# A stick-breaking attention stage: sigmoids by the pair of heads, scan in place in SBUF, and another share-out of copies

## The chip, the cores and the metric

The kernel runs on one core of a Trainium2 chip. The metric is the device time of one execution in microseconds (us). Below, TensorE is also called PE, VectorE DVE, ScalarE ACT and GpSimd POOL, as the profile calls them; SP is the queue that issues most transfers.

## The reference

One decoder block over 2048 positions of width 1024. The change touches one stage of it, the stick-breaking attention with 8 heads of 64:

```
def stick_breaking_attention(q, k, v):
    ...
        logits = jnp.einsum('bqhd,bkhd->bhqk', qi, k, preferred_element_type=jnp.float32) * scale
        mask = key_pos[None, :] < q_pos[:, None]
        log_beta = jax.nn.log_sigmoid(logits)
        log_1m_beta = jnp.where(mask, jax.nn.log_sigmoid(-logits), 0.0)
        after = lax.cumsum(log_1m_beta, axis=3, reverse=True) - log_1m_beta
        w = jnp.where(mask, jnp.exp(log_beta + after), 0.0)
        return jnp.einsum('bhqk,bkhd->bqhd', w.astype(v.dtype), v)
```

A weight is thus sigmoid(z) of its own score times the product of sigmoid(-z) over all later keys that the query may see. The kernel computes it so: two sigmoids of each score, a running product from the last key to the first, and one multiplication.

## The kernel before

The program runs its stages one behind the other: input projection, state-space scan, attention, mix, cross attention, MLP. In the attention (`stick_breaking`, from about 605 to 1050 us) there are four steps of two heads (a = 0 and 1). In a step the 16 blocks of 128 queries are taken in order; block i needs i+1 tiles of 128 keys, cut into units of one to four tiles (128 to 512 columns), the unit with the last keys first. A **slot** is one unit of one head, so slots 2p and 2p+1 are the two heads of one unit: **pair** p. There are 320 slots, 160 pairs: 80 pairs 512 wide, 68 of 384, 8 of 256, 4 of 128.

A slot m goes through the engines so:

- PE `score(m)` (L839, L840, and L842 for the mask on the diagonal): scores into a PSUM buffer `z_ps`, of which there are five.
- ACT `sigmoids(m)`: sigmoid(z) into `on` (L749, SBUF), then sigmoid(-z) in place in `z_ps` (L750).
- DVE `scan(m)` (L784): running product of `z_ps`, from the right, into `left` (SBUF). It first waits until the block that last used this `left` buffer is weighed.
- POOL (L736): `w` = `on` times `left` shifted by one.
- PE `turn(m)` (L854): transposes the tiles of `w` into one of two PSUM banks `wt_ps`. As no unit has more than four tiles, a slot is one group of transposes, and slot m uses bank m % 2.
- ACT or DVE `copies(m)` (L758, L795): the bank out to `wt`. ACT takes two of three slots, DVE the third (`by_act`).
- PE `gather` (L873): every two slots, the product with v; DVE copies the result out (L806).

Each engine runs these in an order fixed by lags. The loops that set it:

```
            for m in range(N + ACT_LAG):
                if m < N:
                    sigmoids(m)
                if m >= ACT_LAG:
                    copies(m - ACT_LAG)
...
            for m in range(N + GATHER_LAG):
                if m + LEAD < N:
                    score(m + LEAD)
                if TURN_LAG <= m < N + TURN_LAG:
                    turn(m - TURN_LAG)
                if m > GATHER_LAG and (m - GATHER_LAG) % 2:
                    gather(m - GATHER_LAG - 1)
```

with LEAD 4, TURN_LAG 3, ACT_LAG 7 and GATHER_LAG 7. So in PE's round m stand score(m+4), turn(m-3) and, in even rounds, the gather of slots m-8 and m-7. In `turn`, slot g waits for the copy of slot g-2, which frees its bank (`wait_copied(pe, g - 2)`).

Of the kernel before, what the change touches and what calls it, by code (L numbers as in the profile page):

```python
# [582 lines left out]
def stick_breaking(nc, q_dram, k_dram, v_dram, yt_dram, ahead):  # L583
# [7 lines left out]
    SLOTS = [(s, a, *u) for s in range(STEPS) for u in UNITS for a in range(2)]  # L591
    N = len(SLOTS)
    PER_STEP = N // STEPS
    ZS, ONS, WS, WTS = 5, 6, 6, 8
    LEAD, TURN_LAG, ACT_LAG, DVE_LAG, GATHER_LAG, Y_LAG = 4, 3, 7, 5, 7, 9
    with ExitStack() as ctx:
        def sb(name, shape, dt=F32):
# [9 lines left out]
        ident16 = sb("ident16", [P, P], BF16)  # L607
        never16 = sb("never16", [P, P], BF16)
        yt = sb("yt", [P, 4, BANK])
        on = [sb(f"on{b}", [P, WIDE]) for b in range(ONS)]  # L610
        left = [[sb(f"left{a}{b}", [P, SEQ + 1]) for b in range(2)] for a in range(2)]
        w = [sb(f"w{b}", [P, WIDE]) for b in range(WS)]
        wt = [sb(f"wt{b}", [P, WIDE // P, P]) for b in range(WTS)]
        one = sb("one", [P, 1])
        z_ps = [ctx.enter_context(nc.psum_tensor(f"a_ps_z{b}", [P, WIDE], F32)) for b in range(ZS)]
        wt_ps = [ctx.enter_context(nc.psum_tensor(f"a_ps_wt{b}", [P, BANK], F32)) for b in range(2)]
        y_ps = ctx.enter_context(nc.psum_tensor("a_ps_y", [P, BANK], F32))

        ahead_loaded = sem("ahead_loaded")
        constants = sem("constants")  # L620
# [17 lines left out]
        groups = [(m, t0, min(4, (s[4] - s[3]) // P - t0)) for m, s in enumerate(SLOTS)  # L638
                  for t0 in range(0, (s[4] - s[3]) // P, 4)]
        first_group = [next(i for i, g in enumerate(groups) if g[0] == m) for m in range(N)] + [len(groups)]  # L640
        by_act = [g % 3 != 2 for g in range(len(groups))]
        acts_before = [sum(by_act[:g]) for g in range(len(groups) + 1)]
        blocks_of = [s * BLOCKS + i for s, a, i, *_ in SLOTS]
        final_slot = [max(m for m in range(N) if blocks_of[m] == n) for n in range(STEPS * BLOCKS)]
# [74 lines left out]
        @block.gpsimd  # L719
        def _(pool):  # L720
            fill_identity(pool, ident[:, :], constants)
            pool.wait_ge(constants, 2)
            pool.tensor_copy(ident16[:, :], ident[:, :]).then_inc(constants, 1)
            pool.memset(never16[:, :], 0.0).then_inc(constants, 1)
            pool.wait_ge(constants, 4)

            pool.affine_select(out=never16[:, :], in_=never16[:, :], compare_op=ALU.is_gt, fill=-1e30, base=0,
                               pattern=[[-1, P]], channel_multiplier=1).then_inc(constants, 1)

            for m, (s, a, i, k0, k1, first, last) in enumerate(SLOTS):  # L730
                at = SEQ - (i + 1) * P
                pool.wait_ge(scanned, m + 1)
                pool.wait_ge(sig_on, m + 1)
                if m >= WS:
                    pool.wait_ge(turned, first_group[m - WS + 1])
                pool.tensor_tensor(w[m % WS][:, 0:k1 - k0], on[m % ONS][:, 0:k1 - k0],  # L736
                                   left[a][i % 2][:, at + k0 + 1:at + k1 + 1], ALU.mult).then_inc(weighed, 1)

        @block.scalar
        def _(act):  # L740
            load_begin(act, 1, slice(0, BANK), begin_loaded[1], begin_loaded[1])

            def sigmoids(m):
                s, a, i, k0, k1, first, last = SLOTS[m]
                z = z_ps[m % ZS][:, 0:k1 - k0]
                act.wait_ge(scored, m + 1)
                if m >= ONS:
                    act.wait_ge(weighed, m - ONS + 1)
                act.activation(on[m % ONS][:, 0:k1 - k0], z, ACT.Sigmoid, scale=SCALE).then_inc(sig_on, 1)  # L749
                act.activation(z, z, ACT.Sigmoid, scale=-SCALE).then_inc(sig_off, 1)  # L750

            def copies(m):
                for g in range(first_group[m], first_group[m + 1]):
                    if by_act[g]:
                        _, t0, n = groups[g]
                        act.wait_ge(turned, g + 1)
                        wait_gathered(act, m - WTS + 1)
                        act.activation(wt[m % WTS][:, t0:t0 + n, :], wt_ps[g % 2][:, 0:n * P].rearrange("p (t q) -> p t q", q=P),  # L758
                                       ACT.Copy).then_inc(copied_a, 1)

            for m in range(N + ACT_LAG):
                if m < N:
                    sigmoids(m)
                if m >= ACT_LAG:
                    copies(m - ACT_LAG)

        @block.vector
        def _(dve):
            for a in range(2):
                for b in range(2):  # L770
                    dve.memset(left[a][b][:, SEQ:SEQ + 1], 1.0).then_inc(ones_ready, 1)
            dve.memset(one[:, :], 1.0).then_inc(ones_ready, 1)
            dve.wait_ge(ones_ready, 5)

            def scan(m):
                s, a, i, k0, k1, first, last = SLOTS[m]
                at = SEQ - (i + 1) * P
                dve.wait_ge(sig_off, m + 1)
                if blocks_of[m] >= 2:

                    dve.wait_ge(weighed, final_slot[blocks_of[m] - 2] + 1)
                if not first:
                    wait(dve, scanned, m - 1)
                dve.tensor_tensor_scan(left[a][i % 2][:, at + k0:at + k1][:, ::-1], z_ps[m % ZS][:, 0:k1 - k0][:, ::-1],  # L784
                                       one[:, 0:1].to_broadcast([P, k1 - k0]),
                                       1.0 if first else left[a][i % 2][:, at + k1:at + k1 + 1],
                                       ALU.mult, ALU.bypass).then_inc(scanned, 1)

            def copies(m):
                for g in range(first_group[m], first_group[m + 1]):  # L790
                    if not by_act[g]:
                        _, t0, n = groups[g]
                        dve.wait_ge(turned, g + 1)
                        wait_gathered(dve, m - WTS + 1)
                        dve.tensor_copy(wt[m % WTS][:, t0:t0 + n, :],  # L795
                                        wt_ps[g % 2][:, 0:n * P].rearrange("p (t q) -> p t q", q=P)
                                        ).then_inc(copied_d, 1)

            def copy_y(m):
                s, a, i, k0, k1, first, last = SLOTS[m]  # L800
                if last and a == 1 and i % 2:
                    part = i // 4
                    two = slice((i % 4 - 1) * P, (i % 4 + 1) * P)
                    wait_gathered(dve, m + 1)
                    wait(dve, y_stored[part], s * DMA)
                    dve.tensor_copy(yt[:, part, two], y_ps[:, 0:2 * P]).then_inc(y_copied, 1)  # L806

            for m in range(N + Y_LAG):
                if m >= Y_LAG:
                    copy_y(m - Y_LAG)  # L810
                if DVE_LAG <= m < N + DVE_LAG:
                    copies(m - DVE_LAG)
                if m < N:
                    scan(m)

        @block.tensor
        def _(pe):
            pe.wait_ge(constants, 5)

            def score(m):  # L820

                s, a, i, k0, k1, first, last = SLOTS[m]
                if s == 0 and i == 0:
                    pe.wait_ge(begin_loaded[a], 5 * DMA)
                elif i == (BANK // P if s == 0 else 0) or i == BLOCKS // 2 and first:
                    half = i // (BLOCKS // 2)
                    pe.wait_ge(q_loaded[half], (s + 1) * 2 * DMA)
                    pe.wait_ge(k_loaded[half], (s + 1) * 8 * DMA)
                wait(pe, scanned, m - ZS + 1)
                c0 = k0  # L830
                while c0 < k1:
                    c1 = min(c0 + BANK - (c0 - k0) % BANK, k1, (c0 // HALF + 1) * HALF)
                    r = (2 * s + c0 // HALF) % 3
                    cols = slice(c0 % HALF, c0 % HALF + c1 - c0)
                    out = z_ps[m % ZS][:, c0 - k0:c1 - k0]
                    diagonal = first and c1 == k1
                    opens = (c0 - k0) % BANK == 0
                    closes = c1 == k1 or (c1 - k0) % BANK == 0
                    pe.matmul(out, q2[a][:, i * P:(i + 1) * P], k2_hi[a][r][:, cols], start=opens, stop=False)  # L839
                    mm = pe.matmul(out, q2[a][:, i * P:(i + 1) * P], k2_lo[a][r][:, cols], start=False, stop=closes and not diagonal)  # L840
                    if diagonal:
                        mm = pe.matmul(z_ps[m % ZS][:, k1 - P - k0:k1 - k0], ident16[:, :], never16[:, :],  # L842
                                       start=False, stop=True)
                    c0 = c1
                mm.then_inc(scored, 1)
# [2490 lines left out]
```

## Time and profile before

| | us |
|---|---|
| median of 3 runs | 2905.58 (2902.11 to 2909.76) |
| the profiled execution, its time | 2907.81 |
| its span from first to last instruction | 2905.0 |
| PE busy in the span | 2723.0 |
| DVE busy | 1841.8 |
| ACT busy | 1370.7 |
| POOL busy | 926.1 |
| the attention, 610 to 1045 us | 435 |
| in it: PE, DVE, ACT, POOL busy | 432.0, 389.1, 382.8, 303.4 |

The time of an execution lies some 3 us above its span. Busy is the union of an engine's records; a PE record runs from a matmul's start to its modelled end, and the next one starts before that end, so a busy PE may still be held up inside.

### The profile page before, as it was taken

To read this page: it belongs to the slowest core of one execution; us is meant where nothing else is said; L and a number is where in the kernel's file an instruction comes from. 1 tells how busy PE (TensorE), PEld (TensorE's weight loads), DVE (VectorE), ACT (ScalarE), POOL (GpSimd) and SP (SyncE) were. 2 spreads that over 40 slices of the span, in tenths; PEclk is the share of its full clock that TensorE was granted. 3 is DMA by queue.
4 is the path that set the end of the run, shared out by engine and by line. 5 is a ranking of instruction groups with operands and counts; after the bars stand their busy time and mean duration, and the time that the engine had idled before them with its cause. 6 is when DMAs were issued, how large, how long until landed. Compare 5 with 4: busy or idle time off the path is not lost. (4 is left out here: it accounts for less than half of the span.)

```text
span 2905.0 us, 43685 instructions
## 1 busy us (share of the span) xinstructions
PE 2723.0 (94%) x14835; PEld 2231.9 (77%) x14835; DVE 1841.8 (63%) x2821; ACT 1370.7 (47%) x2508; POOL 926.1 (32%) x839
## 2 busy tenths in 40 slices
PE   6999977879999989987999899999999999999998
PEld 5888864657777768876888688877888787878787
DVE  5343339868998975546666755565556758484853
ACT  4222224758888863313344455555555424242421
POOL 0010100747676732300000132333332444444442
PEclk9999988989999999998999999999999999999999
DMA  5433345273323133342323243234444465656554
GB/s 175 108 81 93 82 133 76 61 193 92 81 66 91 46 106 102 108 151 81 102 92 117 100 145 123 99 109 150 164 145 141 112 156 115 154 101 171 101 114 85
DMA packets 291145, 328.23 MB, mean 113 GB/s; under 512 B 113817, under 2 KB 220321, under 8 KB 290721
## 3 DMA queue, kind: packets, MB, share of 16 engines
q1 hardware_dynamic: 276704, 291.96, 33.9%
q0 software_dynamic: 13824, 33.56, 7.9%
q8 instruction: 83, 1.36, 0.2%
q10 hardware_dynamic: 464, 0.79, 0.1%
q14 instruction: 70, 0.57, 0.1%
HBM read 206.57 MB, written 126.88 MB: 115 GB/s over the span
## 5 line engine op out<-in xcount | busy, mean ns | idle before, releaser
L3253 PE MATMUL f_ps_bank<-f_big,h_wv 128*128 128x512 f32 x1280 | 503.4, 393 | 25.6 <-DVE f_big L3099 16.2
L3254 PE MATMUL f_ps_bank<-f_big,h_wv 128*128 128x512 f32 x1280 | 500.7, 391 | 0.0
L3255 PE MATMUL f_ps_bank<-f_big,h_wv 128*128 128x512 f32 x1280 | 500.7, 391 | 0.0
L736 POOL TENSOR_TENSOR a_w<-a_on,a_left 128x512 f32<-128x512 f32 (+3 forms) x320 | 304.7, 957 | 141.9 <-DVE a_left L784 128.8
L2996 ACT ACTIVATE h_wv<-h_w_sum 128x512 fp32r<-128x512 f32 x252 | 159.0, 632 | 350.5 <-PE f_ps_bank L3255 349.6
L2939 POOL TENSOR_TENSOR h_w_sum<-h_w_raw 128x512 f32<-128x512 f32 x63 | 90.6, 1439 | 733.4 <-DMA h_w_raw<-in_w_up 443.4
L3253 PEld LDWEIGHTS f_ps_bank<-f_big,h_wv 128*128 128x128 f32 x1280 | 241.8, 189 | 83.2 <-issue 26.2
L3255 PEld LDWEIGHTS f_ps_bank<-f_big,h_wv 128*128 128x128 f32 x1280 | 241.8, 189 | 51.0
L3254 PEld LDWEIGHTS f_ps_bank<-f_big,h_wv 128*128 128x128 f32 x1280 | 242.0, 189 | 49.4
L3095 DVE TENSOR_TENSOR h_wv<-h_w_raw,h_wv 128x512 fp32r<-128x512 f32 x189 | 169.8, 899 | 157.5 <-ACT h_wv L2996 157.4
L2996 ACT ACTIVATE h_wv<-h_w_raw 128x512 fp32r<-128x512 f32 x189 | 118.9, 630 | 195.5 <-PE f_ps_bank L3255 179.2
L3253 PE MATMUL f_ps_bank<-h_hv_first,h_wv 128*128 128x512 f32 x512 | 200.8, 392 | 9.8 <-DVE f_u L3215 3.9
L784 DVE TENSOR_TENSOR_SCAN a_left<-a_ps_z,a_left,a_one 128x384 f32<-128x384 f32 (+2 forms) x192 | 202.7, 1097 | 0.0
L3254 PE MATMUL f_ps_bank<-h_hv_first,h_wv 128*128 128x512 f32 x512 | 200.0, 391 | 0.0
L3255 PE MATMUL f_ps_bank<-h_hv_first,h_wv 128*128 128x512 f32 x512 | 199.9, 390 | 0.0
L749 ACT ACTIVATE a_on<-a_ps_z 128x512 f32<-128x512 f32 (+3 forms) x320 | 171.2, 535 | 56.9 <-PE a_ps_z L842 34.4
L3095 DVE TENSOR_TENSOR h_wv<-h_w_sum,h_wv 128x512 fp32r<-128x512 f32 x252 | 182.9, 726 | 4.6 <-ACT h_wv L2996 0.8
L750 ACT ACTIVATE a_ps_z<-a_ps_z 128x512 f32<-128x512 f32 (+3 forms) x320 | 172.3, 538 | 0.0
L854 PE MATMUL a_ps_wt<-a_ident,a_w 128*128 128x128 f32 x1088 | 172.0, 274 | 0.2 <-DVE a_wt L795 0.2
L839 PE MATMUL a_ps_z<-a_k_hi,a_q 128*128 128x512 f32 (+3 forms) x368 | 154.8, 427 | 17.8 <-DMA a_k_lo<-k 15.0
L515 PE MATMUL p_acc<-p_w_hi,p_ht_hi 128*128 128x512 f32 x384 | 153.2, 399 | 3.6 <-DVE p_w_lo L422 3.6
L308 POOL TENSOR_TENSOR p_qn<-p_qn,p_gq_row 128x512 f32<-128x512 f32 x32 | 41.1, 1295 | 355.9 <-DVE p_qn L440 355.8
(401 smaller groups left out, 6226.6 us busy)
## 6 DMA issues: line engine op xcount, KB each, us to landing
h_w_raw<-in_w_up SPq DMA_DIRECT2D x32, 1024.0 KB, 6.8
a<-h_xr SPq DMA_DIRECT2D x128, 256.0 KB, 3.4
h_w_raw<-a SPq DMA_DIRECT2D x32, 1024.0 KB, 5.2
h_raw<-in_w_down SPq DMA_DIRECT2D x32, 512.0 KB, 6.6
out<-h_xr POOLq DMA_DIRECT2D x64, 256.0 KB, 4.8
out<-h_xr POOLq DMA_DIRECT2D x32, 512.0 KB, 5.6
p_xt<-in_x SPq DMA_DIRECT2D x16, 512.0 KB, 4.6
q<-p_raw SPq DMA_DIRECT2D x64, 128.0 KB, 2.5
```

Source lines behind the costliest of these rows:

```text
L515: pe.matmul(out, ht_hi[b][:, k, rows], w_hi[:, k, cols], start=(k == 0), stop=False)
L736: pool.tensor_tensor(w[m % WS][:, 0:k1 - k0], on[m % ONS][:, 0:k1 - k0], left[a][i % 2][:, at + k0 + 1:at + k1 + 1], ALU.mult).then_inc(we ...
L749: act.activation(on[m % ONS][:, 0:k1 - k0], z, ACT.Sigmoid, scale=SCALE).then_inc(sig_on, 1)
L750: act.activation(z, z, ACT.Sigmoid, scale=-SCALE).then_inc(sig_off, 1)
L784: dve.tensor_tensor_scan(left[a][i % 2][:, at + k0:at + k1][:, ::-1], z_ps[m % ZS][:, 0:k1 - k0][:, ::-1], one[:, 0:1].to_broadcast([P, k1 ...
L839: pe.matmul(out, q2[a][:, i * P:(i + 1) * P], k2_hi[a][r][:, cols], start=opens, stop=False)
L854: mm = pe.transpose(wt_ps[g % 2][:, t * P:(t + 1) * P], w[m % WS][:, (t0 + t) * P:(t0 + t + 1) * P], ident[:, :])
L2996: act.activation(wv(i, 0), W_SRC[i], ACT.Copy).then_inc(w_high.sem, 1)
L3095: dve.tensor_tensor(wv(i, 1), W_SRC[i], wv(i, 0).bitcast(F32), ALU.subtract).then_inc(w_low.sem, 1)
L3253: pe.matmul(o, wv(i, 0)[:, k, :], hv(i, 0)[:, k, :], start=(k == 0), stop=False)
L3254: pe.matmul(o, wv(i, 0)[:, k, :], hv(i, 1)[:, k, :], start=False, stop=False)
L3255: mm = pe.matmul(o, wv(i, 1)[:, k, :], hv(i, 0)[:, k, :], start=False, stop=(k == KH - 1))
```

## The change

Four edits in the attention, and nothing elsewhere:

1. Scores of a pair go into one double-width PSUM buffer `z_ps` of two banks, of which there are two (four banks in place of five). ACT takes sigmoid(z) of both heads in one instruction, and sigmoid(-z) of both in another; both wait for the scores of both slots. `score` waits for the sigmoids of the pair that last used its buffer, where it waited for a scan.
2. sigmoid(-z) goes to `left` in SBUF, and the scan runs in place there. The wait for the block that last used `left` moves from DVE's scan to ACT's second sigmoid.
3. The scan's `one` lies in PSUM, in the eighth bank.
4. ACT takes five of six copies, DVE the sixth (slots g with g % 6 = 5).

The core of the diff:

```
-    ZS, ONS, WS, WTS = 5, 6, 6, 8
+    ZS, ONS, WS, WTS = 2, 3, 6, 8
...
-        by_act = [g % 3 != 2 for g in range(len(groups))]
+        by_act = [g % 6 != 5 for g in range(len(groups))]
...
-                act.wait_ge(scored, m + 1)
-                if m >= ONS:
-                    act.wait_ge(weighed, m - ONS + 1)
-                act.activation(on[m % ONS][:, 0:k1 - k0], z, ACT.Sigmoid, scale=SCALE).then_inc(sig_on, 1)
-                act.activation(z, z, ACT.Sigmoid, scale=-SCALE).then_inc(sig_off, 1)
+                act.wait_ge(scored, 2 * pair + 2)
+                wait(act, weighed, 2 * (pair - ONS + 1))
+                act.activation(on[pair % ONS][:, :, 0:k1 - k0], z, ACT.Sigmoid, scale=SCALE).then_inc(sig_on, 1)
+                if blocks_of[2 * pair] >= 2:
+                    act.wait_ge(weighed, final_slot[blocks_of[2 * pair] - 2] + 1)
+                act.activation(left[i % 2][:, :, at + k0:at + k1], z, ACT.Sigmoid, scale=-SCALE).then_inc(sig_off, 1)
...
             for m in range(N + ACT_LAG):
-                if m < N:
-                    sigmoids(m)
+                if m < N and m % 2 == 0:
+                    sigmoids(m // 2)
                 if m >= ACT_LAG:
                     copies(m - ACT_LAG)
...
-                dve.wait_ge(sig_off, m + 1)
-                if blocks_of[m] >= 2:
-
-                    dve.wait_ge(weighed, final_slot[blocks_of[m] - 2] + 1)
+                dve.wait_ge(sig_off, m // 2 + 1)
...
-                wait(pe, scanned, m - ZS + 1)
+                wait(pe, sig_off, m // 2 - ZS + 1)
```

ACT's order at the first copies of the stage. Before, the sigmoids of slots 7 to 10 (`on` 1 to 4) with the copies of slots 0 and 1 (`wt0`, `wt1`) between them:

```order
278 L749 ACTIVATE a_on1<-a_ps_z2 128x512
279 L750 ACTIVATE a_ps_z2<-a_ps_z2 128x512
280 L758 ACTIVATE a_wt0<-a_ps_wt0 128x128
281 L749 ACTIVATE a_on2<-a_ps_z3 128x384
282 L750 ACTIVATE a_ps_z3<-a_ps_z3 128x384
283 L758 ACTIVATE a_wt1<-a_ps_wt1 128x128
284 L749 ACTIVATE a_on3<-a_ps_z4 128x384
285 L750 ACTIVATE a_ps_z4<-a_ps_z4 128x384
```

And with the change, pairs 3 to 6 (`on` 0, 1, 2, 0) and the copies of slots 0 to 4:

```order
270 L749 ACTIVATE a_on0<-a_ps_z1 128x1024
271 L752 ACTIVATE a_left1<-a_ps_z1 128x2x512
272 L760 ACTIVATE a_wt0<-a_ps_wt0 128x128
273 L749 ACTIVATE a_on1<-a_ps_z0 128x2x384
274 L752 ACTIVATE a_left0<-a_ps_z0 128x2x384
275 L760 ACTIVATE a_wt1<-a_ps_wt1 128x128
276 L760 ACTIVATE a_wt2<-a_ps_wt0 128x256
277 L749 ACTIVATE a_on2<-a_ps_z1 128x2x256
278 L752 ACTIVATE a_left0<-a_ps_z1 128x2x256
279 L760 ACTIVATE a_wt3<-a_ps_wt1 128x256
280 L760 ACTIVATE a_wt4<-a_ps_wt0 128x384
```

The copy of slot 1 stood ahead of the sigmoids of slot 9; now it stands behind both sigmoids of the pair of slots 8 and 9.

PE's order at the same place, before: from turn(1) over score(9), turn(2) and score(10) to turn(3).

```order
1212 L854 MATMUL a_ps_wt1<-a_ident,a_w1 128x128
1213 L839 MATMUL a_ps_z4<-a_k2_hi10,a_q2_1 128x384
1214 L840 MATMUL a_ps_z4<-a_k2_lo10,a_q2_1 128x384
1215 L842 MATMUL a_ps_z4<-a_never16,a_ident16 128x128
1216 L854 MATMUL a_ps_wt0<-a_ident,a_w2 128x128 x2
1217 L839 MATMUL a_ps_z0<-a_k2_hi00,a_q2_0 128x256
1218 L840 MATMUL a_ps_z0<-a_k2_lo00,a_q2_0 128x256
1219 L854 MATMUL a_ps_wt1<-a_ident,a_w3 128x128 x2
```

With the change:

```order
1212 L853 MATMUL a_ps_wt1<-a_ident,a_w1 128x128
1213 L838 MATMUL a_ps_z0<-a_k2_hi10,a_q2_1 128x384
1214 L839 MATMUL a_ps_z0<-a_k2_lo10,a_q2_1 128x384
1215 L841 MATMUL a_ps_z0<-a_never16,a_ident16 128x128
1216 L853 MATMUL a_ps_wt0<-a_ident,a_w2 128x128 x2
1217 L838 MATMUL a_ps_z1<-a_k2_hi00,a_q2_0 128x256
1218 L839 MATMUL a_ps_z1<-a_k2_lo00,a_q2_0 128x256
1219 L853 MATMUL a_ps_wt1<-a_ident,a_w3 128x128 x2
```

PE's work and its order stay; only the score buffers are others.

## Rows read from the trace of the kernel before

**Rows 1.** The page: PE's busy us, share of the span, instructions.

```profile
PE 2723.0 (94%) x14835; PEld 2231.9 (77%) x14835; DVE 1841.8 (63%) x2821; ACT 1370.7 (47%) x2508; POOL 926.1 (32%) x839
```

**Rows 2.** Stretch 610 to 1045: PE, PEld, DVE, ACT, POOL busy; clock; DMA share; GB/s.

```profile
610.00:1045.00 435.00, 431.99 (x4044) 341.18 (x4044) 389.06 (x456) 382.76 (x849) 303.35 (x319) 0.99 0.34 87
```

**Rows 3.** Waits, 610 to 1048 us: who waited for whom, us, times, longest.

```profile
ACT a_on L749 <- PE a_ps_z L842: 28.5, 54, 2.6
PEld a_ps_y L873 <- issue: 25.2, 150, 0.2
PEld a_ps_z L842 <- issue: 23.8, 96, 0.5
...
PEld a_ps_z L839 <- DVE a_left L784: 6.0, 35, 0.2
...
PE a_ps_wt L854 <- DVE a_wt L795: 0.2, 1, 0.2
```

**Rows 4.** Timeline of PE: start us, length us, what.

```profile
658.44 0.49 PE L854 MATMUL a_ps_wt<-a_ident,a_w 128*128 128x128 f32 x3
658.69 0.42 PE L839 MATMUL a_ps_z<-a_k_hi,a_q 128*128 128x384 f32 x1
658.95 0.34 PE L840 MATMUL a_ps_z<-a_k_lo,a_q 128*128 128x384 f32 x1
659.12 0.49 PE L854 MATMUL a_ps_wt<-a_ident,a_w 128*128 128x128 f32 x3
...
666.35 0.39 PE L840 MATMUL a_ps_z<-a_k_lo,a_q 128*128 128x512 f32 x1
666.58 0.60 PE L854 MATMUL a_ps_wt<-a_ident,a_w 128*128 128x128 f32 x4
666.94 0.48 PE L839 MATMUL a_ps_z<-a_k_hi,a_q 128*128 128x512 f32 x1
667.26 0.39 PE L840 MATMUL a_ps_z<-a_k_lo,a_q 128*128 128x512 f32 x1
667.49 0.60 PE L854 MATMUL a_ps_wt<-a_ident,a_w 128*128 128x128 f32 x4
```

**Rows 5.** Timeline of ACT in the same stretch, with the idle time before a row.

```profile
655.83 0.60 ACT L749 ACTIVATE a_on<-a_ps_z 128x512 f32<-128x512 f32 x1 [0.71 <-PE a_ps_z L842]
656.32 0.59 ACT L750 ACTIVATE a_ps_z<-a_ps_z 128x512 f32<-128x512 f32 x1
656.84 0.59 ACT L758 ACTIVATE a_wt<-a_ps_wt 128x512 f32<-128x512 f32 x1
...
661.01 0.49 ACT L749 ACTIVATE a_on<-a_ps_z 128x384 f32<-128x384 f32 x1
661.40 0.48 ACT L750 ACTIVATE a_ps_z<-a_ps_z 128x384 f32<-128x384 f32 x1
661.80 0.48 ACT L758 ACTIVATE a_wt<-a_ps_wt 128x384 f32<-128x384 f32 x1
```

**Rows 6.** Groups by shape: count, busy us, mean ns, idle us before.

```profile
L784 DVE TENSOR_TENSOR_SCAN a_left<-a_ps_z,a_left,a_one 128x512 f32<-128x512 f32 x80 | 98.0, 1264 | 0.0
L750 ACT ACTIVATE a_ps_z<-a_ps_z 128x512 f32<-128x512 f32 x160 | 96.6, 604 | 0.0
L749 ACT ACTIVATE a_on<-a_ps_z 128x512 f32<-128x512 f32 x160 | 96.0, 600 | 25.4 <-PE a_ps_z L842 17.2 <-PE a_ps_z L840 7.2
...
L749 ACT ACTIVATE a_on<-a_ps_z 128x384 f32<-128x384 f32 x136 | 66.9, 492 | 20.6 <-PE a_ps_z L840 11.5 <-PE a_ps_z L842 7.4
```

**Rows 7.** As rows 2, two stretches of the stage ahead.

```profile
474.00:478.00 4.00, 2.62 (x16) 1.67 (x16) 3.96 (x3) 4.00 (x13) 0.00 (x0) 1.00 1.18 135
478.00:482.00 4.00, 1.84 (x10) 1.34 (x11) 3.59 (x24) 3.42 (x11) 0.00 (x0) 0.97 0.86 274
```

**Rows 8.** Timeline of PE at the attention's start, at the lower clock.

```profile
613.89 0.78 PE L839 MATMUL a_ps_z<-a_k_hi,a_q 128*128 128x512 f32 x1
614.46 0.60 PE L840 MATMUL a_ps_z<-a_k_lo,a_q 128*128 128x512 f32 x1
```

More of the change, by code:

```diff
@@ L609, in stick_breaking @@
         yt = sb("yt", [P, 4, BANK])
-        on = [sb(f"on{b}", [P, WIDE]) for b in range(ONS)]
-        left = [[sb(f"left{a}{b}", [P, SEQ + 1]) for b in range(2)] for a in range(2)]
+        on = [sb(f"on{b}", [P, 2, WIDE]) for b in range(ONS)]
+        left = [sb(f"left{b}", [P, 2, SEQ + 1]) for b in range(2)]
         w = [sb(f"w{b}", [P, WIDE]) for b in range(WS)]
         wt = [sb(f"wt{b}", [P, WIDE // P, P]) for b in range(WTS)]
-        one = sb("one", [P, 1])
-        z_ps = [ctx.enter_context(nc.psum_tensor(f"a_ps_z{b}", [P, WIDE], F32)) for b in range(ZS)]
+        z_ps = [ctx.enter_context(nc.psum_tensor(f"a_ps_z{b}", [P, 2, WIDE], F32)) for b in range(ZS)]
         wt_ps = [ctx.enter_context(nc.psum_tensor(f"a_ps_wt{b}", [P, BANK], F32)) for b in range(2)]
         y_ps = ctx.enter_context(nc.psum_tensor("a_ps_y", [P, BANK], F32))
+        one = ctx.enter_context(nc.psum_tensor("a_ps_one", [P, BANK], F32))
         ahead_loaded = sem("ahead_loaded")
@@ L732, in _ @@
                 pool.wait_ge(scanned, m + 1)
-                pool.wait_ge(sig_on, m + 1)
+                pool.wait_ge(sig_on, m // 2 + 1)
                 if m >= WS:
                     pool.wait_ge(turned, first_group[m - WS + 1])
-                pool.tensor_tensor(w[m % WS][:, 0:k1 - k0], on[m % ONS][:, 0:k1 - k0],
-                                   left[a][i % 2][:, at + k0 + 1:at + k1 + 1], ALU.mult).then_inc(weighed, 1)
+                pool.tensor_tensor(w[m % WS][:, 0:k1 - k0], on[m // 2 % ONS][:, a, 0:k1 - k0],
+                                   left[i % 2][:, a, at + k0 + 1:at + k1 + 1], ALU.mult).then_inc(weighed, 1)
         @block.scalar
@@ L741, in _, with sigmoids @@
             load_begin(act, 1, slice(0, BANK), begin_loaded[1], begin_loaded[1])
-            def sigmoids(m):
-                s, a, i, k0, k1, first, last = SLOTS[m]
-                z = z_ps[m % ZS][:, 0:k1 - k0]
-                act.wait_ge(scored, m + 1)
-                if m >= ONS:
-                    act.wait_ge(weighed, m - ONS + 1)
-                act.activation(on[m % ONS][:, 0:k1 - k0], z, ACT.Sigmoid, scale=SCALE).then_inc(sig_on, 1)
-                act.activation(z, z, ACT.Sigmoid, scale=-SCALE).then_inc(sig_off, 1)
+            def sigmoids(pair):
+                s, a, i, k0, k1, first, last = SLOTS[2 * pair]
+                z = z_ps[pair % ZS][:, :, 0:k1 - k0]
+                at = SEQ - (i + 1) * P
+                act.wait_ge(scored, 2 * pair + 2)
[4 more added lines that the diff above has]
+                act.activation(left[i % 2][:, :, at + k0:at + k1], z, ACT.Sigmoid, scale=-SCALE).then_inc(sig_off, 1)
             def copies(m):
@@ L770, in _ @@
                 for b in range(2):
-                    dve.memset(left[a][b][:, SEQ:SEQ + 1], 1.0).then_inc(ones_ready, 1)
-            dve.memset(one[:, :], 1.0).then_inc(ones_ready, 1)
+                    dve.memset(left[b][:, a, SEQ:SEQ + 1], 1.0).then_inc(ones_ready, 1)
+            dve.memset(one[:, 0:1], 1.0).then_inc(ones_ready, 1)
             dve.wait_ge(ones_ready, 5)
@@ L777, in scan @@
                 at = SEQ - (i + 1) * P
-                dve.wait_ge(sig_off, m + 1)
-                if blocks_of[m] >= 2:
-                    dve.wait_ge(weighed, final_slot[blocks_of[m] - 2] + 1)
+                dve.wait_ge(sig_off, m // 2 + 1)
                 if not first:
                     wait(dve, scanned, m - 1)
-                dve.tensor_tensor_scan(left[a][i % 2][:, at + k0:at + k1][:, ::-1], z_ps[m % ZS][:, 0:k1 - k0][:, ::-1],
-                                       one[:, 0:1].to_broadcast([P, k1 - k0]),
-                                       1.0 if first else left[a][i % 2][:, at + k1:at + k1 + 1],
+                part = left[i % 2][:, a, at + k0:at + k1][:, ::-1]
+                dve.tensor_tensor_scan(part, part, one[:, 0:1].to_broadcast([P, k1 - k0]),
+                                       1.0 if first else left[i % 2][:, a, at + k1:at + k1 + 1],
                                        ALU.mult, ALU.bypass).then_inc(scanned, 1)
@@ L834, in score @@
                     cols = slice(c0 % HALF, c0 % HALF + c1 - c0)
-                    out = z_ps[m % ZS][:, c0 - k0:c1 - k0]
+                    out = z_ps[m // 2 % ZS][:, a, c0 - k0:c1 - k0]
                     diagonal = first and c1 == k1
@@ L841, in score @@
                     if diagonal:
-                        mm = pe.matmul(z_ps[m % ZS][:, k1 - P - k0:k1 - k0], ident16[:, :], never16[:, :],
+                        mm = pe.matmul(z_ps[m // 2 % ZS][:, a, k1 - P - k0:k1 - k0], ident16[:, :], never16[:, :],
                                        start=False, stop=True)
```

## The prediction

> **What bounds the kernel now.** I began with the page's busy times: PE is busy 94% of the span [rows 1], so a change that leaves PE's work alone gains only where PE waits. Next, the busy times of the attention alone. In 435 us PE is busy 432, DVE 389, ACT 383, POOL 303 [rows 2]: PE is full, but DVE and ACT have only a tenth left each. A busy PE can hide waits, since its ends are modelled, so the third view is the waits. PE and its weight loads wait 6.0 us for scans and 0.2 us for a copy; the rest is "issue", 25 and 24 us in the two largest rows, in steps of some 0.2 us, which no other engine ends [rows 3]. ACT, for its part, waits 28.5 us for scores in one row [rows 3]. The reader should see that ACT waits for PE here and not the other way: PE sets the pace and is itself fed just in time. What the change can give is therefore about 6 us; what it can cost is whatever new wait it puts before PE. PE's own order does not change.
>
> **What PE waits for, before.** Take turn(g), which needs the copy of slot g-2. Let its round be even (g odd): the copy of the odd slot g-2. Before, ACT ran it behind the sigmoids of slot g+5, that is behind the scores that PE made two rounds earlier. For the first such place, turn(3) needs the copy of slot 1, behind the sigmoids of slot 8; PE made score(8) before turn(1). All of turn(1), score(9), turn(2), score(10) lie between, and ACT needs two sigmoids and a copy. It is in time.
>
> **What the change does to that.** The copy of slot 1 now stands behind both sigmoids of the pair 8/9, and these wait for score(9). Between the end of score(9) and turn(3) PE has just turn(2) and score(10). In that gap ACT must start, do two instructions of double width, and do the copy. This repeats in every even round. I work it out for full pairs.
>
> *PE's side, 512 wide.* The last score matmul starts at 666.35 and lasts 0.39, so it ends at 666.74; the turn that needs the copy starts at 667.49 [rows 4]: 0.75 us.
> *ACT's side.* Start to start, a 512-wide sigmoid(z) takes 0.49 us and sigmoid(-z) 0.52; the copy lasts 0.59 or 0.60 [rows 5]. From 384 to 512 columns a sigmoid's mean grows from 492 to 600 ns [rows 6], 0.108 us for 128 columns, so 512 more cost 0.43. The two wide ones take 0.92 and 0.95. With the copy's 0.60 and two handovers between engines at 0.04 each (my guess) the copy is there 2.55 us after the score's end.
> PE is late by 2.55 - 0.75 = **1.80 us**.
>
> *384 wide.* PE: turn(2) and score(10) start 0.25 and 0.43 us apart (658.44, 658.69, 659.12), and the score's record ends 0.17 behind the turn's start (658.95 + 0.34 against 659.12) [rows 4], so 0.25 + 0.43 - 0.17 = 0.51. ACT: 0.39 and 0.40 start to start [rows 5], each 0.32 longer for 384 more columns: 0.71 and 0.72, a copy of 0.48, handovers 0.08: 1.99. Late by **1.48 us**. For the 12 narrower pairs I take 1.1.
>
> *How often.* The copy in question is that of an odd slot. DVE has the slots with g % 6 = 5, one odd slot in three; there ACT's queue is not in the way, and DVE does the copy ahead of a scan, long before. So two pairs in three are late. (With the old share-out, g % 3 = 2, it would be one odd slot in three too: edit 4 neither makes nor mends this.) Sum: 80 x 1.80 + 68 x 1.48 + 12 x 1.1 = 144 + 101 + 13 = 258; two thirds are 172, less some 3 for the three pairs at the stage's end that no score follows: **169 us**.
>
> Does a late turn leave PE a reserve for the next round? No: the next pair's sigmoids wait for a score that stands behind this turn and the gather on PE. The two hold each other, so the loss comes again each time.
>
> **The other edits.** *ACT's load.* Two instructions fewer per pair, and a sixth more copies: about even, and ACT will idle. Nothing. *Scores' buffers.* score(m+4) waits for the sigmoids of the pair of slot m, which come ahead of the late copy in ACT's queue, and whose scores were made two to three rounds before. Hidden while the copy is late; if it were not, this has about one round's slack. *DVE.* Scans from SBUF instead of PSUM: the trace has no such scan. The bounds are nothing and the POOL lock case below; I take the present 1264 ns for 512 [rows 6]. DVE has at most its present 389 us of work [rows 2] in a stage that grows to 435 + 169 = 604: room for each of the 320 scans to be 0.67 us longer. Fewer copies on DVE give nothing, as DVE is not waited for. *The wait for weighed on ACT's second sigmoid.* It bites where the block between has one unit, in the first five blocks of each step: 16 places. Behind it stand the sigmoid and the late copy, so PE would pay. In the stretched pace POOL has over a pair's time; I take nothing, at most 16 x 1 us. *After the stage* all starts later by the same amount; PE's work there, 94% of it, is unchanged, and transfers issued ahead have more time.
>
> The sigmoid(-z) now writes SBUF. The rows show sigmoid(z) into SBUF at 600 ns and sigmoid(-z) into PSUM at 604 [rows 6]: no difference, so I add none. The Trainium skill (ScalarE: Activation LUTs, "Step-by-step: what each stage is for") says that ScalarE writes faster to PSUM than to SBUF, which speaks against this edit. By the rows the sum stays at 169; by the rule it would be larger by whatever the SBUF write costs more, 107 times. The trace does not bear the rule out at this size.
>
> **Rivals.**
> *The clock falls.* PE will stand idle 1.8 us in each late pair. In the stage ahead the clock stayed full at 2.62 of 4 us busy, and dropped out of a stretch with 1.84 of 4 [rows 7]. PE's work is 432/160 = 2.7 us per pair [rows 2] and a late pair lasts 258/160 = 1.6 us longer: 63% busy, near the first. Against: within one wait it is worse than the mean. At the lower clock a 512-wide score pair of matmuls is 0.57 us apart in place of 0.32 (613.89 to 614.46, 666.94 to 667.26) [rows 4, 8], roughly double. If a fifth of PE's 432 us fell, 86 us more: about 3160.
> *PE does not wait there (the rival of the other side).* If ACT's copy of the odd slot met its turn in time, only the gain would be left: the 6 us of waits for scans and copies, at best also half of the 49 us of issue [rows 3]. That is 2899 down to 2875. It decides if two wide sigmoids and a copy take under 0.75 us; one wide sigmoid alone is longer by the rows. So this needs an error in my reading of the order, not another duration.
> *The change does nothing measurable.* The same, with the gain eaten by the wait for weighed: 2900 to 2912.
> *Scan and POOL in each other's way.* If each scan in SBUF were held by a whole POOL multiplication, 303/320 = 0.95 us, DVE would have 389 + 303 = 692 us of work [rows 2] and be the bound, 88 us beyond the 604: 3163. The scan now has one operand in SBUF and one in PSUM, as before; unlikely.
>
> **How the numbers follow.** The profiled execution took 2907.8 us, 2.2 above the median; 2905.6 + 169 gives 3075. The bounds of the main case: without handovers and with copies at start-to-start 0.48 the 512 case is 1.60, the sum 150: 3055. With whole records in place of start to start (2 x 1.03 + 0.60 + 0.1 = 2.76) it is 2.01, the sum about 192, and 16 more for the weighed wait: 3114. Chances: forecast 0.80 (its own range 3045 to 3115); clock 0.07; scan and POOL 0.05; in time, with gain 0.03; nothing measurable 0.05. The range 3040 to 3130 takes the forecast, most of the scan case and the clock's beginning. Within 0.3% (9 us) is what this kernel's measurement can tell from no change: faster 0.03, same 0.05, slower 0.92.
>
> **What the profile will show.** If right: "PE a_ps_wt" (the turn's line) waiting for "ACT a_wt" some 105 times, longest about 1.8 us, 150 to 180 us in sum, and PE busy in the attention falls from 99% to about 72%; ACT's wait for scores grows past 150 us; the stage lasts near 600 us, the rest stays within 5 us. The wide sigmoid reads 1.03 us. Each step has its sign: if the copy waits for something else, the waits' releaser changes (DVE: the scan case). If the waits are there but the loss is larger, look at the clock. It is wrong altogether if PE's waits for copies stay under 10 us.

## The result, and the profile after

The changed kernel takes 3092.27 us (median; 3089.21 to 3101.42) against 2905.86 before: a ratio of 1.0648, 95% interval 1.0628 to 1.0668, or 186 us more. Forecast was 3075. The profiled execution of the changed kernel took 3101.42 us, 9 above the median, and that of the kernel before 2907.81; so a difference between the two profiles is some 7 us larger than between the medians.

The page's busy times, which answer to [rows 1]:

```profile
PE 2777.3 (90%) x14835; PEld 2256.5 (73%) x14835; DVE 1823.5 (59%) x2768; ACT 1369.1 (44%) x2241; POOL 925.5 (30%) x839
```

ACT has 267 instructions fewer and is as busy as before. The whole difference lies in the attention. Its busy times (PE, PEld, DVE, ACT, POOL, then clock, DMA share, GB/s), from its first matmul to its last, before and after:

```profile
608.00:1051.00 443.00, 439.05 (x4128) 347.53 (x4128) 390.89 (x458) 384.92 (x854) 304.66 (x320) 0.99 0.34 87
```

```profile
608.00:1246.00 638.00, 490.62 (x4128) 369.50 (x4128) 369.03 (x405) 383.57 (x587) 303.91 (x320) 0.94 0.24 60
```

443 us have become 638, and the rest of the span is 2905.0 - 443 = 2462 before and 3099.0 - 638 = 2461 after. PE has the same 4128 matmuls in the stage, and is idle for 147 us of it, against 4 before. Its granted clock is lower too: 0.94 in place of 0.99. Read in slices of 10 us, with two levels, full (2.4 GHz) and half (1.2 GHz), 82 us of the stage ran at the lower one, against 13 before.

One late turn, in the timelines of PE and ACT (start us, length us, what, idle time before). The pair's last score is the row at 837.53; it ends at 837.92.

```profile
837.53 0.39 PE L839 MATMUL a_ps_z<-a_k_lo,a_q 128*128 128x512 f32 x1
837.76 0.49 PE L853 MATMUL a_ps_wt<-a_ident,a_w 128*128 128x128 f32 x3
838.01 0.42 PE L838 MATMUL a_ps_z<-a_k_hi,a_q 128*128 128x384 f32 x1
838.26 0.34 PE L839 MATMUL a_ps_z<-a_k_lo,a_q 128*128 128x384 f32 x1
840.49 0.75 PE L853 MATMUL a_ps_wt<-a_ident,a_w 128*128 128x128 f32 x3 [1.89 <-issue]
841.17 1.55 PE L872 MATMUL a_ps_y<-a_wt,a_v 128*64 128x128 f32 x12
842.65 0.69 PE L838 MATMUL a_ps_z<-a_k_hi,a_q 128*128 128x384 f32 x1
843.13 0.53 PE L839 MATMUL a_ps_z<-a_k_lo,a_q 128*128 128x384 f32 x1
```

```profile
837.96 1.02 ACT L749 ACTIVATE a_on<-a_ps_z 128x1024 f32<-128x1024 f32 x1 [1.74 <-PE a_ps_z L839]
838.88 1.02 ACT L752 ACTIVATE a_left<-a_ps_z 128x1024 f32<-128x1024 f32 x1
839.79 0.99 ACT L760 ACTIVATE a_wt<-a_ps_wt 128x512 f32<-128x512 f32 x2
843.69 0.81 ACT L749 ACTIVATE a_on<-a_ps_z 128x768 f32<-128x768 f32 x1 [2.92 <-PE a_ps_z L839]
```

ACT waits 1.74 us for the score, starts 0.04 after its end, takes 0.92 and 0.91 for the two wide sigmoids, and then does the first of its two copies. With the 0.60 of [rows 5] this one ends at 840.39, an estimate; PE's turn starts at 840.49, 2.57 us after the score's end. Then PE works and ACT waits 2.92 us. The two engines take turns. The rows from 841.17 on also show the lower clock: 12 gather matmuls in 1.55 us (0.88 at full clock, for instance at 836.39), the score's two matmuls 0.48 apart (0.25 at 838.01).

The waits of the stage, which answer to [rows 3] (who waited for whom: us, times, longest):

```profile
POOL a_w L736 <- DVE a_left L784: 275.4, 111, 10.6
ACT a_on L749 <- PE a_ps_z L839: 143.1, 91, 3.5
...
ACT a_on L749 <- PE a_ps_z L841: 110.0, 64, 6.3
...
PE a_ps_wt L853 <- issue: 80.3, 59, 2.0
...
PE a_ps_wt L853 <- POOL a_w L736: 60.0, 43, 1.9
...
PE a_ps_wt L853 <- ACT a_wt L760: 1.0, 1, 1.0
```

PE idles 141.3 us in 103 places, all before a turn. The names are a trap. The turn waits for two things, its weights from POOL and the copy from ACT. The profile puts 59 waits down to "issue", 43 to POOL and one to ACT. In the late turn above POOL had ended its multiplication long before:

```profile
836.68 2.20 POOL L736 TENSOR_TENSOR a_w<-a_on,a_left 128x512 f32<-128x512 f32 x2 [1.30 <-DVE a_left L784]
```

That is 838.88, 1.6 us ahead of the turn. The engine whose work ends just ahead of the wait's end is ACT. That the copy is what the turns wait for is shown by the runs below, not by these names.

### The profile page after: what moved, and what is told of

The parts are those of the page before. It is cut to its first block and busy times, and to the rows that moved or that the text cites. A ratio compares the mean times of both kernels' runs of the same rounds, so it can differ in the third digit from the quotient of the medians.

```text
span 3099.0 us, 43083 instructions
## 1 busy us (share of the span) xinstructions
PE 2777.3 (90%) x14835; PEld 2256.5 (73%) x14835; DVE 1823.5 (59%) x2768; ACT 1369.1 (44%) x2241; POOL 925.5 (30%) x839
## 5 line engine op out<-in xcount | busy, mean ns | idle before, releaser
L784 DVE TENSOR_TENSOR_SCAN a_left<-a_left,a_ps_one 128x512 f32<-128x512 f32 (+3 forms) x320 | 330.2, 1080 | 67.6 <-ACT a_left L752 67.5
L853 PE MATMUL a_ps_wt<-a_ident,a_w 128*128 128x128 f32 x1088 | 186.0, 290 | 141.9 <-issue 80.3
L853 PEld LDWEIGHTS a_ps_wt<-a_ident,a_w 128*128 128x128 f32 x1088 | 131.0, 148 | 179.4 <-issue 99.8
L749 ACT ACTIVATE a_on<-a_ps_z 128x1024 f32<-128x1024 f32 (+3 forms) x160 | 143.7, 898 | 253.3 <-PE a_ps_z L839 143.1
L838 PE MATMUL a_ps_z<-a_k_hi,a_q 128*128 128x512 f32 (+3 forms) x368 | 162.7, 448 | 19.1 <-DMA a_k_lo<-k 14.8
L872 PE MATMUL a_ps_y<-a_wt,a_v 128*64 128x128 f32 x2176 | 162.6, 291 | 0.0
```

Source lines behind the costliest of these rows:

```text
L749: act.activation(on[pair % ONS][:, :, 0:k1 - k0], z, ACT.Sigmoid, scale=SCALE).then_inc(sig_on, 1)
L784: dve.tensor_tensor_scan(part, part, one[:, 0:1].to_broadcast([P, k1 - k0]), 1.0 if first else left[i % 2][:, a, at + k1:at + k1 + 1], ALU ...
L853: mm = pe.transpose(wt_ps[g % 2][:, t * P:(t + 1) * P], w[m % WS][:, (t0 + t) * P:(t0 + t + 1) * P], ident[:, :])
L872: mm = pe.matmul(y_ps[a * HEAD:(a + 1) * HEAD, i % 2 * P:(i % 2 + 1) * P], v[a][(2 * s + half) % 3][:, cols], wt[(m + a) % WTS][:, t, :], ...
```

## The experiments

Each ratio is to the kernel before as timed beside that run; its medians there are 2906.01, 2906.23 and 2907.09 us.

### The copy ahead of the sigmoids

```
             for m in range(N + ACT_LAG):
-                if m < N and m % 2 == 0:
-                    sigmoids(m // 2)
-                if m >= ACT_LAG:
-                    copies(m - ACT_LAG)
+                pair_due = m < N and m % 2 == 0
+                if pair_due and m >= ACT_LAG:
+                    copies(m - ACT_LAG)
+                if pair_due:
+                    sigmoids(m // 2)
+                if not pair_due and m >= ACT_LAG:
+                    copies(m - ACT_LAG)
```

> The change, but in even rounds ScalarE's copy of the odd slot stands ahead of the pair's two sigmoids instead of behind them; nothing else differs. Queue theory (the turn waits for a copy that stands behind sigmoids that wait for the newest score): the loss goes, 2900 to 2915 us, attention about 442 us, TensorE idle before turns under 10 us. Rival, the two double score buffers or the double-width sigmoids themselves hold TensorE up: stays above 3050 us. Rival, the scan in SBUF and GpSimd hinder each other: also stays, with scans longer than 1.3 us.

Measured: 2912.53 us, ratio to before 1.0018 (1.0009 to 1.0028). In every second round one copy of ACT moved ahead of two sigmoids, and 180 of the 186 us are gone. The attention:

```profile
608.00:1061.00 453.00, 445.10 (x4128) 346.71 (x4128) 366.46 (x405) 380.20 (x587) 304.25 (x320) 0.99 0.33 85
```

453 us, 11 longer than the 442 expected. The double buffers, the wide sigmoids and the scan in SBUF are all still there, so none of them made the big loss by itself: it took the copy's place behind the wide sigmoids.

### Which slots' copies: all odd ones on DVE, or all on ACT

```
-        by_act = [g % 6 != 5 for g in range(len(groups))]
+        by_act = [g % 2 == 0 for g in range(len(groups))]
```

> The change with another share-out: VectorE takes the copies of all odd slots, ScalarE of all even ones (160 each). Queue theory: no turn is late, since only odd slots' copies on ScalarE were; VectorE's work rises to some 450 us and bounds the attention, 2910 to 2930 us. Rival, ScalarE's load or the double-width instructions as such: the same time as the next run, which has the same number of copies on each engine.

The mirror has `g % 2 == 1`.

> The mirror of the run before: ScalarE takes the copies of all odd slots, VectorE of all even ones (160 each). Queue theory: the turn is late in every even round, not in two of three, so one and a half times the loss of the change: 2906 + 1.5 x 186 = 3185, between 3160 and 3210 us. Rival, ScalarE's load: same as the run before, below the change's 3092 since ScalarE has 107 copies fewer.

Measured: 2916.39 us (ratio 1.0032, 1.0019 to 1.0044) and 3184.87 us (1.0948, 1.0925 to 1.0971). Both give each engine 160 copies; only which ones differs, and 268 us hang on it. The mirror came within 1 us of one and a half times the change's loss; both losses include a part from the lower clock, 0.92 over the mirror's stage and 0.94 over the change's. Its largest waits before turns:

```profile
PEld a_ps_wt L853 <- issue: 199.5, 126, 2.2
PE a_ps_wt L853 <- issue: 169.9, 125, 1.9
```

In the first run I had expected DVE to become the bound at some 450 us of work; it was busy 402.74 us of 435:

```profile
610.00:1045.00 435.00, 428.37 (x3955) 332.53 (x3956) 402.74 (x498) 329.56 (x469) 296.27 (x312) 0.99 0.35 88
```

PE was still at 428 of 435 there. The time fell in the expected range, but the reason given for its upper half did not show.

### The turn a round later

```
-    LEAD, TURN_LAG, ACT_LAG, DVE_LAG, GATHER_LAG, Y_LAG = 4, 3, 7, 5, 7, 9
+    LEAD, TURN_LAG, ACT_LAG, DVE_LAG, GATHER_LAG, Y_LAG = 4, 4, 7, 5, 7, 9
```

> The change with TURN_LAG 4 instead of 3, one number: TensorE's turns come a round later, ScalarE's order stays. Between the pair's last score and the turn that needs the late copy stand then two more scores and a gather, some 2.8 us in place of 0.75, against 2.55 for sigmoids and copy. Queue theory: the loss goes from this side too, 2905 to 2920 us. Rival, ScalarE's order as such costs the time: stays above 3050 us.

Measured: 2912.56 us, ratio 1.0020 (1.0010 to 1.0029). ACT's order is that of the change, PE's distance is longer, and the loss is gone as well. So it is the distance between the two queues that counts, not either order alone.

### Work in the wait, for the clock

```
                 wait(pe, sig_off, m // 2 - ZS + 1)
+                if m % 2 == 0 and m >= 10 and by_act[m - 9]:
+                    part = slice(0, 256)
+                    for _ in range(4):
+                        pe.matmul(z_ps[m // 2 % ZS][:, a, part], q2[a][:, i * P:(i + 1) * P],
+                                  k2_hi[a][2 * s % 3][:, part], start=True, stop=True)
```

> The change with extra work for TensorE where it would wait: ahead of the score between the pair's last score and each late turn, four more matmuls of 256 columns into the same score buffer, overwritten by the score itself (the output stays what it was). They take some 0.5 us of a wait of 1.5 to 1.8. If part of the loss is the clock, which fell to the lower level for 82 us of the attention: it stays high, and the time falls by 15 to 30 us to about 3070 although TensorE does more. If the clock has no part: 3092 or a little more.

Measured: 3074.81 us, ratio 1.0579 (1.0561 to 1.0597), clear of the change's 1.0628 to 1.0668. The attention, with 416 matmuls more in the trace:

```profile
608.00:1220.00 612.00, 509.26 (x4544) 395.43 (x4544) 368.39 (x404) 383.46 (x587) 303.88 (x320) 0.99 0.25 63
```

The clock is back at 0.99, and 17.5 us of the median went with it (26 us of the stage between the two profiled executions). More work on the waiting engine made the kernel faster. What is left is 169 us above before and 162 above the run with the copy ahead, 2912.53, which has the same edits and no late turns. PE in this run:

```profile
838.45 0.72 PE L832 MATMUL a_ps_z<-a_k_hi,a_q 128*128 128x256 f32 x4
839.00 0.40 PE L843 MATMUL a_ps_z<-a_k_hi,a_q 128*128 128x512 f32 x1
839.24 0.40 PE L844 MATMUL a_ps_z<-a_k_lo,a_q 128*128 128x512 f32 x1
840.82 0.63 PE L858 MATMUL a_ps_wt<-a_ident,a_w 128*128 128x128 f32 x4 [1.19 <-issue]
841.38 0.88 PE L877 MATMUL a_ps_y<-a_wt,a_v 128*64 128x128 f32 x12
```

The four filling matmuls start 0.55 us ahead of the score behind them and the idle time is 1.19. The late turn starts 2.57 us after the end of the pair's last score (837.86 + 0.39), as in the pair shown above, so the filling lies wholly inside the wait. The gather behind it takes its 0.88.

### The share-out, taken back and alone

The change with `by_act = [g % 3 != 2 ...]`:

> The change with the old share-out of copies (ScalarE two of three, VectorE slots with g % 3 = 2), so without edit 4. Queue theory: odd slots on ScalarE are still two in three, so the same loss, 3085 to 3100 us. Rival, the added copies load ScalarE: 107 - 53 fewer copies of 0.5 us each, some 27 us less, 3065 us.

The kernel before with `by_act = [g % 6 != 5 ...]`:

> The kernel before with edit 4 alone (ScalarE five of six copies). TensorE sets the pace, and each copy on ScalarE stands behind scores two rounds older than in the change: 2903 to 2912 us, same as before, with ScalarE some 27 us busier. Rival, ScalarE's load counts (383 + 27 of 435 us): 2915 to 2935 us.

Measured: 3092.35 us (1.0636, 1.0618 to 1.0654) and 2905.80 us (0.9998, 0.9989 to 1.0008). Edit 4 does nothing measurable in either kernel, though it makes ACT busier in the second, 400.65 us in place of 382.76 [rows 2] of the same 435 (18 us more, where I expected 27):

```profile
610.00:1045.00 435.00, 430.13 (x4032) 340.45 (x4033) 360.26 (x402) 400.65 (x902) 301.82 (x318) 0.99 0.34 88
```

### The scan's one in SBUF

The run with the copy ahead of the sigmoids, and in it:

```
-        one = ctx.enter_context(nc.psum_tensor("a_ps_one", [P, BANK], F32))
+        one = sb("one", [P, 1])
```

> The run with the copy ahead of the sigmoids, but with the scan's one in SBUF instead of PSUM, so that the scan has two operands in SBUF. If VectorE and GpSimd exclude each other then (each instruction held by the other's), the sum of both, 356 + 296 of 435 us there, makes some 650 us or more of a stage of 452: about 3110 us or above, scans or multiplications longer or waiting. If they do not: 2912 us as there.

Measured: 3011.45 us, ratio 1.0361 (1.0344 to 1.0379): 99 us more than with the one in PSUM, half of what I expected if the two exclude each other. Scan and multiplication of 512 columns, first with one in PSUM, then in SBUF (count, busy us, mean ns, idle us before):

```profile
L787 DVE TENSOR_TENSOR_SCAN a_left<-a_left,a_ps_one 128x512 f32<-128x512 f32 x160 | 190.6, 1235 | 27.7 <-ACT a_left L752 27.2
L736 POOL TENSOR_TENSOR a_w<-a_on,a_left 128x512 f32<-128x512 f32 x160 | 174.9, 1093 | 93.0 <-DVE a_left L787 65.4 <-PE a_ps_wt L856 19.9 <-ACT a_on L749 3.5
```

```profile
L736 POOL TENSOR_TENSOR a_w<-a_on,a_left 128x512 f32<-128x512 f32 x160 | 301.5, 1912 | 10.6 <-DVE a_left L787 10.6
L787 DVE TENSOR_TENSOR_SCAN a_left<-a_left,a_one 128x512 f32<-128x512 f32 x160 | 280.8, 1805 | 5.9 <-ACT a_left L752 5.8
```

### Everything but the pairs, and both remedies

The kernel before with edits 2 to 4; its sigmoids stay slot by slot:

```
-    ZS, ONS, WS, WTS = 5, 6, 6, 8
+    ZS, ONS, WS, WTS = 4, 6, 6, 8
...
-                act.activation(z, z, ACT.Sigmoid, scale=-SCALE).then_inc(sig_off, 1)
+                if blocks_of[m] >= 2:
+                    act.wait_ge(weighed, final_slot[blocks_of[m] - 2] + 1)
+                act.activation(left[a][i % 2][:, at + k0:at + k1], z, ACT.Sigmoid, scale=-SCALE).then_inc(sig_off, 1)
...
-                wait(pe, scanned, m - ZS + 1)
+                wait(pe, sig_off, m - ZS + 1)
```

> Edits 2 to 4 without the pairing: sigmoids slot by slot as before, four single score buffers released by the second sigmoid, sigmoid(-z) into SBUF, scan in place there with its one in PSUM, ScalarE five of six copies. Queue theory: the copy of slot g-2 stands behind scores two rounds older again, so no late turn: 2900 to 2908 us, the 6 us of waits for scans gone, perhaps a little faster than before. Rival, the scan in SBUF or the wait for weighed on ScalarE costs: 2915 us or more.

The change with the copy ahead and TURN_LAG 4 together:

> The change with both remedies: copy of the odd slot ahead of the sigmoids, and turns a round later. If the 6 us that each remedy alone still stands above before come from turns or copies just missed: 2904 to 2908 us. If they come from the longer fill and drain of a stage that works by pairs or from score buffers: 2911 to 2918 us, no better than either.

Measured: 2907.03 us (1.0001, 0.9992 to 1.0010) and 2916.50 us (1.0033, 1.0021 to 1.0045). Edits 2 to 4 without the pairs are neither a loss nor a gain: of the 6.0 us that weight loads waited for scans, 2.9 are left, now for sigmoid(-z), and the time does not show it. The 6.5 and 6.3 us that the two remedies leave above before are not turns or copies just missed, since both together are no better (9.4 above). They go with the pairs. No version here beats the kernel before.

The profiles show when this rest arises. The first 30 and the first 400 us of the stage, before and then with the copy ahead:

```profile
608.00:638.00 30.00, 26.57 (x181) 19.74 (x181) 21.61 (x29) 24.15 (x60) 16.75 (x21) 0.83 0.99 240
608.00:1008.00 400.00, 396.57 (x3697) 313.44 (x3697) 355.92 (x420) 351.26 (x785) 277.29 (x294) 0.99 0.37 95
```

```profile
608.00:638.00 30.00, 25.68 (x164) 18.64 (x164) 18.60 (x24) 19.70 (x34) 15.27 (x19) 0.77 0.98 236
608.00:1008.00 400.00, 393.56 (x3613) 305.68 (x3614) 325.80 (x364) 337.96 (x525) 269.97 (x287) 0.98 0.37 95
```

PE is 17 matmuls behind after 30 us and 84 after 400. At some 9 matmuls per us these are 2 and 9 us, so most of the rest builds up along the stage and is not its fill. PE's weight loads wait 7.7 us for sigmoid(-z) there, where they waited 6.0 us for scans [rows 3]:

```profile
PEld a_ps_z L841 <- ACT a_left L752: 7.7, 45, 0.2
```

That is too small a change to be all of it.

## Why the prediction was right, and where not

**What bounds the kernel: right.** PE sets the pace; DVE and ACT, nine tenths busy, are no bound. ACT took more copies at no cost, and halving PE's waits for scans gave nothing measurable.

**The late turn: right in place, cause and size.** In the pair shown the turn started 2.57 us after the score's end; the forecast for the copy of a full pair was 2.55. Moving the copy, moving the turn, or giving the odd slots to DVE each removes the loss but for 6 to 10 us; giving all odd slots to ACT makes it one and a half times as large.

**The sum of 169 us: close.** The filled run, with the clock up, stands 162 us above the run with the copy ahead. The profile of the change gives nearly the same: PE idles 141.3 us in 103 places, and the score's record ends 0.17 us after the point at which the turn would have started (838.60, against 838.43), which adds 103 x 0.17 = 18. That makes 159 us, in 103 places where I counted two thirds of 157, 105; it may be a little low, as work of PE at the lower clock, where it falls between a score and a turn, covers more of the wait.

**The clock: the step that missed.** I had it as a rival at 0.07, all or nothing by its wording, because PE would be busy 63% of a late pair. It fell all the same, for 82 us of the stage, in single short stretches, alongside the forecast case. Its cost is 17.5 us by the medians of the filled and the unfilled run. The main case should have carried a term for it. The medians make a ladder: 6.5 us from before to the run with the copy ahead (the pairing), 162 from there to the filled run (the late turns), 17.5 from there to the change (the clock), 186 in all. The forecast had 169, nothing and nothing for late turns, pairing and clock, so its 3075 is 17 us short.

**The wide instructions: right.** The group of 80 sigmoids of 1024 columns:

```profile
L749 ACT ACTIVATE a_on<-a_ps_z 128x1024 f32<-128x1024 f32 x80 | 82.1, 1026 | 122.5 <-PE a_ps_z L841 66.2 <-PE a_ps_z L839 56.3
L752 ACT ACTIVATE a_left<-a_ps_z 128x1024 f32<-128x1024 f32 x80 | 81.5, 1019 | 0.0
```

1.03 us was forecast. The one that writes SBUF is, at 1019 ns, no slower than the same sigmoid of 604 ns into PSUM plus 0.43. So the rule cited from the Trainium skill (ScalarE: Activation LUTs), that writing PSUM is faster, cost nothing here that a trace can show.

**Edits held to cost nothing: right for three, some 6 us off for the fourth.** The share-out, the scan in SBUF (1235 ns with 512 columns, where the scan from PSUM took the 1264 of [rows 6]) and the wait for weighed cost nothing measurable. The pairing itself costs some 6 us even when no turn is late; I had put ACT's saved instructions and the buffers at nothing. What makes these 6 us was not settled.

**The signs in the profile: the main one was wrong.** I wrote that the turn would be seen waiting for ACT's copy some 105 times. The waits are there, 103 of them, 141 us in sum (forecast 150 to 180), the longest 2.0 us; but the profile names ACT in one. By my own test ("if the copy waits for something else, the releaser changes") I would have read POOL into it. PE's busy share fell to 77%, not 72%, as each record's modelled end covers part of a wait and the lower clock lengthens records. The stage lasts 638 us, where I wrote near 600. ACT's waits for scores, 253 us, and the unchanged rest of the program are as forecast.

**Scan and POOL: right for this kernel,** where the scan has one operand in SBUF. With both there it cost 99 us in the run with the copy ahead; in the change itself this was not tried.

## What to carry to other kernels

When two instructions of an in-order engine are fused, the fused one waits for the later of the two inputs, and so does everything queued behind it. Before fusing, take each buffer that is released from behind that place, and compare the two distances: what the other engine has to do between producing the last input and needing the buffer (here 0.75 us for full pairs), and what the fused engine does from that input to the release (2.55 us by the forecast, 2.57 in the pair shown). How busy either engine was did not show it here; a swap of two queue entries, or one lag, can be the whole difference.

## What the runs showed of the hardware

**The clock fell with PE 77% busy in the mean.** The engine had been idle 1.4 us in the mean before each late turn, at most 2.0 us at a time, and was granted the lower level in short stretches, 82 us in all. With 0.55 us of overwritten work in each wait the clock read 0.99 over the stage, though waits of up to 1.5 us remained.

**A scan with two operands in SBUF and a POOL multiplication hold each other up.** At 512 columns the scan went from 1235 to 1805 ns and the multiplication from 1093 to 1912. That the two interact is shown by the multiplication, whose instruction is unchanged; how much of the scan's growth is its own is open, as no run has this scan without POOL at work. Whole instructions one after the other, with the lengths that they have in the run with the one in PSUM, would need 650 us (320 scans of 1.08 us in the mean and 304 us of multiplications); the stage took 552:

```profile
608.00:1160.00 552.00, 475.69 (x4128) 360.16 (x4128) 527.91 (x404) 386.13 (x587) 522.69 (x320) 0.95 0.27 70
```

So whole instructions did overlap. Their fixed parts may be what overlapped. From 384 to 512 columns a scan grows by 252 ns (983 to 1235) and a multiplication by 226 ns (865 to 1091) in the change:

```profile
L736 POOL TENSOR_TENSOR a_w<-a_on,a_left 128x384 f32<-128x384 f32 x136 | 116.9, 865 | 119.2 <-DVE a_left L784 96.4 <-ACT a_on L749 14.7 <-PE a_ps_wt L853 5.9
...
L784 DVE TENSOR_TENSOR_SCAN a_left<-a_left,a_ps_one 128x384 f32<-128x384 f32 x136 | 127.5, 983 | 15.2 <-ACT a_left L752 15.2
```

Together that is 0.478 us for each of the stage's 1088 tiles, 520 us, which fits into 552; that the fixed parts overlap is an estimate from these numbers, and no run separates them. The Trainium skill (SBUF — State Buffer, "SBUF: two separate sides") describes the pair of ports that both engines share as an exclusive lock held for the whole instruction. The trace agrees if the time that counts is that of the columns; by whole records it does not. My expectation of the full 650 us took the records, and was too high. With the scan's one in PSUM neither engine slowed: 1235 and 1093 ns.
